# A hybrid decoder layer on eight cores: first projection by parts, three output banks, w_v splits and key norm powers moved, a 32-token pool halo

## The chip, the cores and the metric

The kernel runs on all 8 cores of one Trainium2 chip. Each core works on its own, without exchange: core c computes the 128 output tokens of block c and holds the input of the tokens up to them. The metric is the device time in microseconds of the slowest core. The profile shows one execution, on the slowest of its cores.

Engines: PE is TensorE (matmuls; PEld its weight loads), DVE is VectorE, ACT is ScalarE, POOL is GpSimd, SP is SyncE, which issues nearly all transfers.

## What is computed

One layer with three token mixers that read the same normed input through one projection, 1024 tokens of width 1024 in float32:

```python
h = rms_norm(x, norm_g)
(aq, ak, av, az, iq, ik, iw, pu, pz, gq, gk, gv, gg, gz) = split_columns(h @ w_in)
# A: 6 heads x 64, q and k normed per head; an indexer picks 256 keys per query
score = einsum(relu(iq @ ik.T), iw);  idx = top_k(causal(score), 256)
ya = attention(q, k[idx], v[idx]) * silu(az)
# B: per group g of 64 channels, window w in 2, 4, 8, 16
pooled = mean(pu over the last w tokens) - pu
yb = (pooled @ pool_w[g]) * pool_scale * silu(pz)
# C: gated linear attention, 4 heads, forget gate from gg
yc = rms_norm(gla(gq, gk, gv, glog)) * silu(gz)
out = x + concat(ya, yb, yc) @ w_out
```

The pool windows reach at most 15 tokens back, so a core needs a few tokens of the block before its own (the halo) for `pu`.

## The kernel before

A core's 1024 tokens are T = 8 tiles of 128; its own tile is OWN = 7, the tile before it HALO = 6. The contraction (D = 1024) runs over K = 8 chunks of 128 rows of `xT`, the transposed input. The order on every engine is written out by hand, one block of code for each, with semaphores between them.

**Split products.** Most projections are made of a high and a low part of either operand: `hi` is the value rounded to float32r, `lo` the rest, and `three` (L408) adds hi*hi, hi*lo and lo*hi in PSUM. The input is split by ACT (`hT_hi`, L863 and L868) and DVE (`hT_lo`, L1083 and L1091); DVE also adds the squares up (`sq_sum`, L1098). The weights are split by POOL (L1326 and L1327, `split`), those of the own tile by ACT (`own_hi`, L901) and POOL (`own_lo`, L1335). SP loads raw weights into a ring of RAW = 3 buffers: load i waits for the split of i - 3 (`w_ready`).

**First projection (L458).** Over chunks k, then tiles t: `bank[t]` gathers `w_a` (ik, gg, iw, ak: 468 columns) for all tiles. Chunk 0 arrives in FIRST = 4 pieces of 256 tokens, the others in halves of 512. In the middle of chunk 6 PE makes the sums of squares (L478) into the last bank; before tile 7 of chunk 6 it waits for DVE to read them (`rtmp`, `ms_ready`). POOL makes `rstd` from it, and ACT scales each bank into `a_tok` with it. In chunk 7, after tile 3, PE makes the indexer queries.

**Scores and search.** PE makes the indexer products, ACT their relu, DVE adds the four heads (`scores`, L1137, `dots_added`), then finds the 256th largest score by 31 rounds of a count (L1150). Inside the rounds DVE also sums the squares of the keys (`kss`, `ktmp`, after round SUM_AT) and scales keys (L1157) with `rk`, which POOL makes as a power, one instruction per tile (`key_norms`, L1361).

**Slots.** The rest of the projections runs in SLOTS = 16 slots s: slots 0 to 7 make `w_g` for tile s, 8 to 15 `w_v` for tile s - 8. Between and in the middle of the tiles' products PE makes the chunks m = 0 to 39 of the own tile's projection (`own_chunk`): two per slot up to slot 7, then three. Chunks 0 to 7 (aq) are plain fp32 matmuls of `hT_own`, which POOL makes at L1349; chunks 8 to 15 (pu and gq, 448 columns) are split products and have three more matmuls for the halo tile (256 columns, `bank[4]`); 16 to 31 are the gates, 32 to 39 gv. Chunk m waits for `own_lo` m. NORMS_IN says in which slot POOL makes which key norm powers. The halo result goes to `u_halo` (slot 8), `pooled` (slot 9) multiplies by `band` and `pool_map` (slot 13) by the pool weights.

**End.** After the slots come attention and the state of C, then the output projection `out` in `bank[2]` and `bank[3]` (512 columns each); DVE adds x in three parts (OUT_PARTS) as the banks end, and SP stores each part.

## Time and profile before

| | us |
|---|---|
| times of three runs | 219.71, 220.27, 237.16 |
| median | 220.27 |
| the profiled execution | 219.73 |
| its span, slowest core (4) | 218.0 |
| spans of the eight cores | 217.2 to 218.0 |
| PE busy in the span | 209.3 |
| DVE busy | 150.6 |
| POOL busy | 118.6 |
| ACT busy | 103.7 |

The span is the time from the first to the last instruction. The granted TensorE clock is 1.00 (the upper level, 2.4 GHz) in nearly all of it. Busy shares are averages over stages with different limits: where PE is busy throughout, a hole of another engine costs nothing, and where PE waits, the profile names who ended the wait. Matmuls overlap, so a row's duration is longer than its distance to the next row.

### The profile page before, as it was taken

To read this page: it belongs to the slowest core of one execution; us is meant where nothing else is said; L and a number is where in the kernel's file an instruction comes from. 1 tells how busy PE (TensorE), PEld (TensorE's weight loads), DVE (VectorE), ACT (ScalarE), POOL (GpSimd) and SP (SyncE) were. 2 spreads that over 40 slices of the span, in tenths; PEclk is the share of its full clock that TensorE was granted. 3 is DMA by queue.
4 is the path that set the end of the run, shared out by engine and by line. 5 is a ranking of instruction groups with operands and counts; after the bars stand their busy time and mean duration, and the time that the engine had idled before them with its cause. 6 is when DMAs were issued, how large, how long until landed. Compare 5 with 4: busy or idle time off the path is not lost.

```text
span 218.0 us, 3771 instructions; the slowest of 8 cores (217.2 to 218.0 us)
## 1 busy us (share of the span) xinstructions
PE 209.3 (96%) x1393; PEld 178.5 (82%) x1393; DVE 150.6 (69%) x308; ACT 103.7 (48%) x196; POOL 118.6 (54%) x121
## 2 busy tenths in 40 slices
PE   7989999999999999899999999999999999999994
PEld 5878888978687989799988899898878879987541
DVE  2299999657789999999999999994237372222102
ACT  5494484343545498553638437666082505220100
POOL 0289929578808299999989648796901000000200
PEclk9999999999999999999999999999999999999999
DMA  5899797304682315341343434236799999130002
GB/s 135 204 334 276 205 293 203 81 9 102 140 260 73 80 45 145 88 128 51 99 130 114 144 103 125 63 101 120 241 171 254 327 293 350 57 93 6 0 0 96
DMA packets 16434, 31.28 MB, mean 143 GB/s; under 512 B 2336, under 2 KB 8608, under 8 KB 16160
## 3 DMA queue, kind: packets, MB, share of 16 engines
q1 hardware_dynamic: 16272, 31.04, 50.4%
q8 instruction: 11, 0.18, 0.4%
q14 instruction: 7, 0.06, 0.1%
...
## 4 chain that ended last, share of the span: by engine, by line
PE 53%; DVE 17%; POOL 16%; issue 6%; DMA 3%; ACT 2%; SPq 1%; DVEq 0%; ACTq 0%; POOLq 0%
PE ps L410 8%; PE ps L745 8%; DVE sq_sum L1098 7%; PE ps L412 7%; PE ps L411 7%; POOL own_lo L1335 7%; PE ps L819 6%; POOL rk L1361 4%; DMA x_raw<-in_xT 3%; PE ps L640 3%; PE ps L726 3%; PE ps L710 2%; DVE relus L1150 2%; POOL nl L1366 2%; POOL nl L1375 2%
## 5 line engine op out<-in xcount | busy, mean ns | idle before, releaser
L1335 POOL TENSOR_TENSOR own_lo<-raw,own_hi 128x512 fp32r<-128x512 f32 (+2 forms) x32 | 43.2, 1366 | 10.5 <-ACT own_hi L901 10.0
L1150 DVE TENSOR_SCALAR_CACHE_REDUCE relus<-scores,cand 128x1024 uint8<-128x1024 f32 x32 | 40.6, 1269 | 0.0
L901 ACT ACTIVATE own_hi<-raw 128x512 fp32r<-128x512 f32 (+2 forms) x32 | 18.7, 592 | 17.5 <-DMA raw<-in_w_own 8.9
L410 PE MATMUL ps<-wa_hi,hT_hi 128*128 128x468 f32 x64 | 24.7, 387 | 1.0 <-DVE hT_lo L1091 0.6
L411 PE MATMUL ps<-wa_lo,hT_hi 128*128 128x468 f32 x64 | 24.3, 380 | 0.0
L412 PE MATMUL ps<-wa_hi,hT_lo 128*128 128x468 f32 x64 | 24.1, 376 | 0.0
L1434 POOL TENSOR_SCALAR gtmp<-gss 128x4 f32<-128x4 f32 x1 | 0.2, 193 | 40.2 <-ACT osq L1065 40.2
L410 PE MATMUL ps<-wg_hi,hT_hi 128*128 128x288 f32 x64 | 20.6, 322 | 0.3
L410 PE MATMUL ps<-wv_hi,hT_hi 128*128 128x288 f32 x64 | 18.9, 296 | 0.5 <-PE ps L412 0.3
L411 PE MATMUL ps<-wg_lo,hT_hi 128*128 128x288 f32 x64 | 18.9, 295 | 0.0
L411 PE MATMUL ps<-wv_lo,hT_hi 128*128 128x288 f32 x64 | 18.9, 295 | 0.0
L412 PE MATMUL ps<-wv_hi,hT_lo 128*128 128x288 f32 x64 | 18.9, 295 | 0.0
L412 PE MATMUL ps<-wg_hi,hT_lo 128*128 128x288 f32 x64 | 18.9, 295 | 0.0
L1098 DVE TENSOR_TENSOR sq_sum<-sq_sum,x_sq 128x512 f32<-128x512 f32 x14 | 18.0, 1288 | 0.0
L410 PE MATMUL ps<-own_hi,hT_hi 128*128 128x512 f32 (+3 forms) x40 | 15.2, 381 | 1.1 <-POOL own_lo L1335 1.1
L410 PEld LDWEIGHTS ps<-wa_hi,hT_hi 128*128 128x128 f32 x64 | 12.3, 192 | 4.0 <-POOL wa_lo L1327 1.0
L1091 DVE SCALAR_TENSOR_TENSOR hT_lo<-x_raw,norm_g,hT_hi 128x512 fp32r<-128x512 f32 x14 | 12.9, 924 | 2.5 <-ACT hT_hi L868 2.5
L412 PE MATMUL ps<-own_hi,hT_lo 128*128 128x512 f32 (+3 forms) x40 | 14.2, 356 | 0.0
L411 PE MATMUL ps<-own_lo,hT_hi 128*128 128x512 f32 (+3 forms) x40 | 14.2, 355 | 0.0
L410 PEld LDWEIGHTS ps<-wg_hi,hT_hi 128*128 128x128 f32 x64 | 12.0, 188 | 2.5 <-issue 1.8
L412 PEld LDWEIGHTS ps<-wa_hi,hT_lo 128*128 128x128 f32 x64 | 12.2, 190 | 1.6
L410 PEld LDWEIGHTS ps<-wv_hi,hT_hi 128*128 128x128 f32 x64 | 12.0, 188 | 1.7 <-issue 1.3
...
## 6 DMA issues: line engine op xcount, KB each, us to landing
...
```

Source lines behind the costliest of these rows:

```text
L410: mm(out, a_hi, b_hi, start=start, stop=False, **more)
L411: mm(out, a_hi, b_lo, start=False, stop=False, **more)
L412: return mm(out, a_lo, b_hi, start=False, stop=stop, **more)
L640: last = mm(bank[6 + hh][:, tiles(2 * i, 2)], qT[rows, p, :], kT[rows, p, tiles(4 * half + 2 * i, 2)], start=True, stop=True)
L745: last = mm(bank[2 * half + c // 2][:, (c % 2) * GKW:(c % 2 + 1) * GKW], xu[i % XRAW][:, tiles(c)], ed[:, t, :], start=(n == 0 and c % 2 = ...
L819: last = mm(bank[2 + half], turned, wo[:, k, cols], start=(k == 0), stop=(k == K - 1))
L901: run(own_hi[m % RING][:, 0:own_width(m)], raw[:, i % RAW, 0:own_width(m)], ACT.Copy).then_inc(own_rounded, 1)
L1091: vec.scalar_tensor_tensor(out=hT_lo[:, k, cols], in0=x_raw[:, i % 8, :], scalar=norm_g[:, k:k + 1], in1=hT_hi[:, k, cols].bitcast(F32), o ...
L1098: vec.tensor_tensor(sq_sum[:, cols], sq_sum[:, cols], x_sq[:, i % 2, :], ALU.add).then_inc(sq_added, 1)
L1150: link(vec.tensor_scalar(out=seen[:, 0:S], in0=scores[:, :], scalar1=threshold, scalar2=None, op0=op, op1=ALU.add, accum_out=cnt[:, :]))
L1335: gp.tensor_tensor(own_lo[m % RING][:, 0:width], raw[:, own_at(m) % RAW, 0:width], own_hi[m % RING][:, 0:width].bitcast(F32), ALU.subtract ...
L1361: gp.tensor_tensor(rk[:, cols], ktmp[:, cols], neghalf[:, cols], ALU.pow).then_inc(rk_ready, 1)
```

## The change

1. Chunks 0 and 1 of the first projection go by parts: for a pair of tiles (for the last four tiles in chunk 1) PE makes all hi*hi, then all hi*lo, then all lo*hi, each with its own wait. The first half of chunk 1 arrives in two pieces of 256 tokens.
2. PE's wait for `ms_ready` moves from tile 7 of chunk 6 to tile 7 of chunk 7; DVE waits for the last matmul of chunk 6 before it reads the sums.
3. POOL splits all of `w_v` ahead of `hT_own`; SP loads it ahead of `w_aq`. POOL's wait for `dots_added` goes.
4. SUM_AT goes from 2 to 1, and the powers from slots 1, 2, 3 and 5 (two each) to slots 1 (six) and 2 (two).
5. The halo is made for 32 tokens in slot 12 by plain fp32 matmuls of `h_halo` (POOL, slot 9) and `w_pu`, which ACT loads in four transfers in slots 8 to 11. Chunk k goes to the 32 PSUM rows of k % 4; the band table's second part has its 32 rows four times, so that the product with it also adds the four. `r_halo` holds the norm of those tokens four times, in four small transfers. `u_halo` moves to slot 13, `pooled` from slot 9 to 13, `pool_map` from 13 to 15.
6. The output goes to three banks of 512, 256 and 256 columns, with a matmul for each.

```diff
-PIECES += [(k, 512 * half, 512 * half + 512) for k in range(1, K) for half in range(2)]
-NORMS_IN = {1: (0, 1), 2: (2, 3), 3: (4, 5), 5: (6, 7)}
-SUM_AT = 2
+PIECES += [(1, 0, 256), (1, 256, 512), (1, 512, 1024)] + [(k, 512 * half, 512 * half + 512) for k in range(2, K) for half in range(2)]
+NORMS_IN = {1: (0, 1, 2, 3, 4, 5), 2: (6, 7)}
+SUM_AT = 1
...
@@ sync
-            load_to(shared_at(2, 5))
+            load_to(shared_at(2, K - 1) + 1)
...
+            sp.wait_ge(rstd_ready, 1)
+            for j in range(P // HB):
+                sp.dma_start(r_halo[HB * j:HB * (j + 1), :], rstd[P - HB:P, HALO:HALO + 1]).then_inc(halo_in, 16)
...
@@ tensor
+            def by_parts(k, first, end):
+
+                group = [(bank[t][:, 0:WA], hT_hi[:, k, tiles(t)], hT_lo[:, k, tiles(t)]) for t in range(first, end)]
+                if k == 0:
+                    pe.wait_ge(w0_rounded, 1)
+                    pe.wait_ge(hi_ready, first // 2 + 1)
+                else:
+                    pe.wait_ge(w_ready, k)
+                    pe.wait_ge(hi_ready, FIRST + first // 2 + 1 if first < 4 else pieces(3))
+                for out, h_hi, _ in group:
+                    mm(out, h_hi, wa_hi[:, k, :], start=(k == 0), stop=False)
                 if k == 0:
                     pe.wait_ge(w0_split, 1)
...
+                for out, h_hi, _ in group:
+                    mm(out, h_hi, wa_lo[:, k, :], start=False, stop=False)
+                pe.wait_ge(hT_ready, first // 2 + 1 if k == 0 else (FIRST + first // 2 + 1 if first < 4 else pieces(3)))
+                for out, _, h_lo in group:
+                    mm(out, h_lo, wa_hi[:, k, :], start=False, stop=False)
+
+            for t in range(0, T, 2):
+                by_parts(0, t, t + 2)
+            by_parts(1, 0, 2)
+            by_parts(1, 2, 4)
+            by_parts(1, 4, T)
+            for k in range(2, K):
+                pe.wait_ge(w_ready, k)
                 for t in range(T):
-                    if k == K - 2 and t == T - 1:
+                    if k == K - 1 and t == T - 1:
                         pe.wait_ge(ms_ready, 1)
...
-                if b == PG_:
-                    if k == 0:
-                        pe.wait_ge(z_kept, 3)
-                    last = three(bank[4][:, 0:PW], hT_hi[:, k, tiles(HALO)], hT_lo[:, k, tiles(HALO)],
-                                 hi[:, 0:PW], lo[:, 0:PW], k == 0, k == K - 1)
...
+            def halo():
+
+                pe.wait_ge(z_kept, 4)
+                pe.wait_ge(pu_in, 4 * 16)
+                pe.wait_ge(h_halo_ready, 1)
+                for k in range(K):
+                    rows = slice(HB * (k % 4), HB * (k % 4) + HB)
+                    last = mm(bank[4][rows, 0:PW], h_halo[:, k, :], w_pu[:, k, :], start=(k < 4), stop=(k >= 4))
+                last.then_inc(halo_made, 1)
...
@@ scalar
+                if 8 <= s <= 11:
+                    act.wait_ge(b_made, T)
+                    two = slice(2 * (s - 8), 2 * (s - 7))
+                    act.dma_start(w_pu[:, two, :], d["w_pu"][:, two, :]).then_inc(pu_in, 16)
...
-                if s == 10:
+                if s == 13:
+                    act.wait_ge(halo_made, 1)
+                    act.wait_ge(halo_in, 16 * (P // HB))
+                    run(u_halo[:, :], bank[4][:, 0:PW], ACT.Copy, scale=r_halo[:, :]).then_inc(halo_kept, 1)
+                if s == 14:
...
@@ vector
             dve.wait_ge(ss_made, 1)
+            dve.wait_ge(tile_added, 1)
...
-                vec.tensor_tensor(outb[:, first:end], bank[2 + n][:, first - 512 * n:end - 512 * n], x_own[:, first:end],
+            for part, (first, end) in enumerate(OUT_PARTS):
+                dve.wait_ge(out_made, part + 1)
+                vec.tensor_tensor(outb[:, first:end], bank[2 + part][:, 0:end - first], x_own[:, first:end],
...
@@ gpsimd
-            for i in range(2 * K, 2 * K + 4):
+            for i in range(2 * K, 3 * K):
                 split(i)
             pool.wait_ge(a_made, T)
...
-            pool.wait_ge(dots_added, IH)
-            for i in range(2 * K + 4, 3 * K):
-                split(i)
...
                 if s == 9:
+                    pool.wait_ge(b_made, T)
+                    late = slice(OWN * P - HB, OWN * P)
+                    gp.tensor_tensor(h_halo[:, :, :], hT_hi[:, :, late].bitcast(F32), hT_lo[:, :, late].bitcast(F32), ALU.add).then_inc(
+                        h_halo_ready, 1)
```

Instruction order, three places. First POOL, from `hT_own` to `own_lo` of chunk 13, before the change (`rk` are the key norm powers, `nl` the addition for the gates, `own_lo` the chunks 8, 9, ... in turn):

```order
L1349 TENSOR_TENSOR hT_own<-hT_hi,hT_lo 128x1024
...
L1355 TENSOR_TENSOR qgain<-qgain,kgain 128x64
L1361 TENSOR_TENSOR rk<-ktmp,neghalf 128x6 x2
L1335 TENSOR_TENSOR own_lo<-raw,own_hi 128x448
L1361 TENSOR_TENSOR rk<-ktmp,neghalf 128x6 x2
L1335 TENSOR_TENSOR own_lo<-raw,own_hi 128x448
L1375 TENSOR_TENSOR nl<-nl,sp_r 128x768
L1335 TENSOR_TENSOR own_lo<-raw,own_hi 128x448
L1361 TENSOR_TENSOR rk<-ktmp,neghalf 128x6 x2
L1335 TENSOR_TENSOR own_lo<-raw,own_hi 128x448 x3
```

And the same stretch of POOL in the changed kernel:

```order
L1413 TENSOR_TENSOR hT_own<-hT_hi,hT_lo 128x1024
L1416 TENSOR_TENSOR qgain<-qgain,kgain 128x64
L1422 TENSOR_TENSOR rk<-ktmp,neghalf 128x6 x6
L1399 TENSOR_TENSOR own_lo<-raw,own_hi 128x448
L1422 TENSOR_TENSOR rk<-ktmp,neghalf 128x6 x2
L1399 TENSOR_TENSOR own_lo<-raw,own_hi 128x448
L1436 TENSOR_TENSOR nl<-nl,sp_r 128x768
L1399 TENSOR_TENSOR own_lo<-raw,own_hi 128x448 x4
```

Six powers instead of two stand ahead of `own_lo` of chunk 8, eight instead of four ahead of chunk 9, and none behind; the four w_v splits that followed `hT_own` now stand ahead of it.

PE in slot 4, at own chunk 8, before the change (`own_hi,hT_hi 128x448` is the chunk, the rows of 256 columns are its halo):

```order
L410 MATMUL ps<-own_hi,hT_hi 128x448
L411 MATMUL ps<-own_lo,hT_hi 128x448
L412 MATMUL ps<-own_hi,hT_lo 128x448
L410 MATMUL ps<-own_hi,hT_hi 128x256
L411 MATMUL ps<-own_lo,hT_hi 128x256
L412 MATMUL ps<-own_hi,hT_lo 128x256
L410 MATMUL ps<-wg_hi,hT_hi 128x288
```

PE in the changed kernel, the same chunk and then the end of slot 12:

```order
L423 MATMUL ps<-own_hi,hT_hi 128x448
L424 MATMUL ps<-own_lo,hT_hi 128x448
L425 MATMUL ps<-own_hi,hT_lo 128x448
L423 MATMUL ps<-wg_hi,hT_hi 128x288
...
L611 MATMUL ps<-nl,const 128x192
L621 MATMUL ps<-w_pu,h_halo 32x256 x8
L423 MATMUL ps<-own_hi,hT_hi 128x512
```

The three halo matmuls are gone from each of the eight chunks, and eight matmuls with 32 output rows stand behind the suffix sums of slot 12.

## Rows read from the trace of the kernel before

**Rows 1.** The page, part 1: busy time, share and instructions of each engine.

```profile
PE 209.3 (96%) x1393; PEld 178.5 (82%) x1393; DVE 150.6 (69%) x308; ACT 103.7 (48%) x196; POOL 118.6 (54%) x121
```

**Rows 2.** Waits of PE: who waited for whom, us in total, times, longest.

```profile
PE ps L410 <- POOL own_lo L1335: 1.1, 2, 0.9
```

**Rows 3.** Timeline, first projection: start, us, engine line operation [idle before, releaser].

```profile
5.70 0.73 PE L410 MATMUL ps<-wa_hi,hT_hi 128*128 128x468 f32 x1
...
9.99 1.20 POOL L1327 TENSOR_TENSOR wa_lo<-raw,wa_hi 128x468 fp32r<-128x468 f32 x1
...
11.22 0.38 PE L412 MATMUL ps<-wa_hi,hT_lo 128*128 128x468 f32 x1
...
12.18 0.46 PE L410 MATMUL ps<-wa_hi,hT_hi 128*128 128x468 f32 x1 [0.58 <-DVE hT_lo L1091]
...
40.32 1.86 PE L478 MATMUL ps<-ones,sq_sum 128*128 128x1 f32 x16
...
44.66 0.48 PE L410 MATMUL ps<-wa_hi,hT_hi 128*128 128x468 f32 x1 [0.46 <-DVE rtmp L1103]
```

**Rows 4.** Timeline of DVE and POOL around the sums of squares.

```profile
38.89 1.29 DVE L1098 TENSOR_TENSOR sq_sum<-sq_sum,x_sq 128x512 f32<-128x512 f32 x1
42.23 2.29 DVE L1100 TENSOR_TENSOR wiq_lo<-w_iq,wiq_hi 128x2048 fp32r<-128x2048 f32 x1 [2.06 <-ACT wiq_hi L876]
...
44.75 1.66 POOL L1345 TENSOR_TENSOR rstd<-rtmp,neghalf 128x8 f32<-128x8 f32 x1 [3.41 <-DVE rtmp L1103]
```

**Rows 5.** Timeline, 50 to 66 us; last, landing times of w_aq's two transfers.

```profile
50.86 0.74 POOL L1326 TENSOR_SCALAR wv_hi<-raw 128x288 fp32r<-128x288 f32 x1
...
54.96 0.80 SPq L368 DMA_DIRECT2D w_aq<-in_w_own  x2
...
57.00 2.35 POOL L1349 TENSOR_TENSOR hT_own<-hT_hi,hT_lo 128x1024 f32<-128x1024 f32 x1
...
57.08 2.29 DVE L1131 TENSOR_SCALAR iw<-a_tok 128x4 f32<-128x4 f32 x1
...
62.96 2.68 DVE L1137 SCALAR_TENSOR_TENSOR scores<-relus_late,iw,scores 128x1024 f32<-128x1024 f32 x2 [0.82 <-ACT relus_late L907]
...
DMA to landing us min/median/max: 7.2/8.2/9.2
```

**Rows 6.** Timeline of DVE and POOL, key sums to own_lo of chunk 10.

```profile
69.39 1.27 DVE L1150 TENSOR_SCALAR_CACHE_REDUCE relus<-scores,cand 128x1024 uint8<-128x1024 f32 x1
...
71.21 1.27 DVE L1150 TENSOR_SCALAR_CACHE_REDUCE relus<-scores,cand 128x1024 uint8<-128x1024 f32 x1
...
74.75 0.19 DVE L1146 TENSOR_SCALAR ktmp<-kss 128x48 f32<-128x48 f32 x1
...
75.02 2.63 POOL L1361 TENSOR_TENSOR rk<-ktmp,neghalf 128x6 f32<-128x6 f32 x2 [3.85 <-DVE ktmp L1146]
...
82.41 1.85 POOL L1375 TENSOR_TENSOR nl<-nl,sp_r 128x768 f32<-128x768 f32 x1
84.22 1.48 POOL L1335 TENSOR_TENSOR own_lo<-raw,own_hi 128x448 fp32r<-128x448 f32 x1
```

**Rows 7.** Timeline of PE: own chunks 10 (and its halo), 11 and 19.

```profile
86.18 0.37 PE L410 MATMUL ps<-own_hi,hT_hi 128*128 128x448 f32 x1
...
86.80 0.28 PE L410 MATMUL ps<-own_hi,hT_hi 128*128 128x256 f32 x1
...
89.84 0.47 PE L410 MATMUL ps<-own_hi,hT_hi 128*128 128x448 f32 x1 [0.91 <-POOL own_lo L1335]
...
111.22 0.50 PE L410 MATMUL ps<-own_hi,hT_hi 128*128 128x512 f32 x1 [0.20 <-POOL own_lo L1335]
```

**Rows 8.** Timeline of PE: gate transposes with 32 output rows; own chunks 0 to 2.

```profile
62.22 0.65 PE L455 MATMUL ps<-const,a_tok 128*32 128x128 f32 x16
...
65.69 2.10 PE L498 MATMUL ps<-w_aq,hT_own 128*128 128x384 f32 x6
```

**Rows 9.** Timeline of DVE: the two additions behind the last matmul.

```profile
214.97 0.76 DVE L1310 TENSOR_TENSOR outb<-ps,x_own 128x256 f32<-128x256 f32 x2 [1.81 <-PE ps L819]
```

More of the change, by code:

```diff
@@ L36 @@
 GB = 32
+HB = 32
 TAU = 16.0
@@ L189, in program @@
         place([("w_aq", [P, K, AW], F32, W0 + 12288), ("hT_own", [P, K, P], F32, W0 + 24576)])
-        place([("gate", [P, D], F32, W1),
+        place([("gate", [P, D], F32, W1), ("w_pu", [P, K, PW], F32, W1 + 4096), ("h_halo", [P, K, HB], F32, W1 + 12288),
                ("ed", [P, T - 1, GKW], F32, ATOK),
@@ L217, in program @@
         v_ = placed
-        (w_aq, hT_own, hT_hi, hT_lo, wa_hi, wa_lo, wg_hi, wg_lo, wv_hi, wv_lo, raw, w_iq, wiq_hi, wiq_lo, ikT, iqT, relus_late,
+        (w_pu, h_halo, w_aq, hT_own, hT_hi, hT_lo, wa_hi, wa_lo, wg_hi, wg_lo, wv_hi, wv_lo, raw, w_iq, wiq_hi, wiq_lo, ikT, iqT, relus_late,
          a_tok, x_raw, x_sq, sq_sum, nl, gk, v_tok, kT, q_tok, qT, nlp, pscale, scores, relus, ggT,
@@ L223, in program @@
             v_[n] for n in (
-                "w_aq hT_own hT_hi hT_lo wa_hi wa_lo wg_hi wg_lo wv_hi wv_lo raw w_iq wiq_hi wiq_lo ikT iqT relus_late a_tok "
+                "w_pu h_halo w_aq hT_own hT_hi hT_lo wa_hi wa_lo wg_hi wg_lo wv_hi wv_lo raw w_iq wiq_hi wiq_lo ikT iqT relus_late a_tok "
                 "x_raw x_sq sq_sum nl gk v_tok kT q_tok qT nlp pscale scores relus ggT iq_tok ksq ksq_late sp_r "
@@ L812, in _, with out @@
             last.then_inc(s0_made, 1)
-            def out(first, end, half):
-                cols = slice(512 * half, 512 * half + 512)
+            def out(first, end, part):
+                cols = slice(*OUT_PARTS[part])
                 for k in range(first, end):
@@ L818, in out @@
                     turned = mix[:, tiles(k)] if k < PAIRS else mixT[:, k, :]
-                    last = mm(bank[2 + half], turned, wo[:, k, cols], start=(k == 0), stop=(k == K - 1))
+                    last = mm(bank[2 + part][:, 0:cols.stop - cols.start], turned, wo[:, k, cols], start=(k == 0), stop=(k == K - 1))
                 return last
@@ L841, in _ @@
             out(0, 3, 1)
+            out(0, 3, 2)
             pe.wait_ge(mix_c, 1)
```

67 lines of the change are left out of this document (43 added, 24 removed).

## The prediction

> **What bounds the kernel now.** I read the engine line first: TensorE (PE) is busy for 209.3 of 218.0 us [rows 1], so the span is its work plus a few holes, and what the change is worth is PE time removed, PE holes closed and PE holes opened. The list of waits comes second: the one that bears on the diff most is PE's 1.1 us for `own_lo`, which GpSimd (POOL) makes [rows 2]. Then the timelines around the places of the diff. POOL's rows from 75 us on follow one another without a hole [rows 6], and its products are used soon after they are ready. The profiled execution took 219.73 us, 1.73 more than its span; the sum below is made on the span and 1.73 added. The median of the runs shown, 220.27, lies 0.5 above that execution.
>
> **First part of the first projection.** PE starts on real work at 5.70 us without an idle time before it, since the warm-up matmuls have just ended [rows 3], so letting it begin before `w0_split` gives at most 0.1; I take 0. At 12.18 PE stands 0.58 us for `hT_lo` of chunk 1 (0.75 against the pitch of 0.21, from the matmul at 11.22) [rows 3]. In the new order the hi*hi and hi*lo products of tiles 0 and 1 go first and the chunk-1 piece is half as long, and `wa_lo` of chunk 1 ends at 9.99 + 1.20 = 11.19, before PE wants it at 11.22 + 0.21 = 11.43: this hole goes, -0.7. But PE then reaches the sums of squares at 39.6 instead of 40.32 [rows 3], while VectorE (DVE), which has no hole in this stretch, delivers the last `sq_sum` at 38.89 + 1.29 = 40.18 [rows 4]. Half a piece lands perhaps 0.3 us earlier, so PE waits there to about 39.9: 0.4 of the 0.7 remain. Next, the wait for `rtmp` before 44.66 (0.46, some 0.6 with the drain, as at chunk 1) [rows 3] moves to the last tile of chunk 7 and vanishes, as DVE reads the sums at 44.2 to 44.5 either way, behind `wiq_lo` [rows 4]. PE at the index queries is then 1.0 to 1.1 us ahead; it cannot be more, since they wait for `a_tok`, which waits for POOL's `rstd` (1.66 us) [rows 4]. Credit so far: **-1.1**.
>
> **w_v split ahead of hT_own.** Before, POOL made four w_v splits, then `hT_own` at 57.00 (2.35 us), then sat until `dots_added` at 62.96 + 2.68 = 65.64, then came four more splits [rows 5]. Now all eight splits run first; four took from 50.86 to 57.00 with their loads, so the next four end near 62.8 and `hT_own` follows, then at the earliest, at 66 at the latest if DVE's products come between. `w_aq` is loaded behind the last w_v on the SyncE queue, three loads later, near 58.2 instead of 54.96; it took 7.2 us to its first landing [rows 5], so 65.4. PE used both at 65.69 before [rows 8], and would at 64.6 with the credit. It may lose the credit here, and more. The sum doesn't depend on this, as the next paragraph shows. What matters is when DVE finishes the four `scores` products, since the key norms follow. They are 1.1 us earlier by PE's credit in their last input (62.96 before), but share their time with POOL: at 57.08 a four-element DVE operation lasted 2.29 us, as long as `hT_own` [rows 5]. Bounds for the end of `scores`: 65.2 (0.4 earlier than 65.64) and 66.8 (blocked once for a whole `hT_own` less overlap). I take 65.9, nearer the middle since at least one of the splits will meet a product.
> The Trainium skill ("SBUF — State Buffer", section Who interferes with whom) says that a DVE instruction with two SBUF inputs and a GpSimd instruction that reads SBUF exclude each other for a whole instruction. By it the upper bound would be the likelier one, 0.9 us above what I take; the 2.29 us row agrees with it.
>
> **Key norm powers moved up.** The centre of the forecast. Before, `ktmp` was ready at 74.94, then POOL ran 2 powers (1.3 us each), `own_lo` 8, 2 powers, `own_lo` 9 (until 82.41), the gate addition, `own_lo` 10 (ready 85.70), 2 powers, `own_lo` 11 [rows 6]. PE used 10 at 86.18, and stood 0.91 for 11 [rows 7]. Now 6 powers stand ahead of 8 and 2 more ahead of 9. The key sums are one search round earlier (the counts of two rounds start at 69.39 and 71.21, so 1.82 us [rows 6]). With `scores` ending at 65.9, `ktmp` is at 65.9 + 9.30 - 1.82 = 73.4. Then six powers 7.9, own_lo 8 at 82.4; two powers 2.6 and 1.15, own_lo 9 at 86.2; the gate addition and own_lo 10, 3.25, at **89.4**. PE would be ready for chunk 10 at 86.18 - 1.1 - 0.7 = 84.4. So a stall of some 5 us, spread over chunks 8, 9 and 10, swallows everything gained before it, the late `hT_own` too.
> After chunk 10 POOL has no powers left: own_lo 11, 12 and 13 follow by 93.4, and 19 by 109.3, each before PE wants it.
>
> **Halo.** In each of the eight chunks, three matmuls of 256 columns follow three of 448 (86.80 after 86.18, 0.62 for the three); at 256/448 of that they cost 0.36 per chunk, 2.9 us in all [rows 7]; these 24 go. From chunk 10 to 11 PE took 89.84 - 86.18 = 3.66, less the wait and its drain (1.05) and 0.36, 2.25; from chunk 11 to chunk 19 it took 111.22 - 89.84 = 21.38 before [rows 7], now less 5 x 0.36 and less the 0.20 wait, 19.4. So chunk 19 is at 89.4 + 2.25 + 19.4 = 111.1, against 111.22: **-0.1**. All the gain of 1.1 + 2.9 + 1.1 (waits for own_lo) is gone there.
> The eight new fp32 matmuls (32 tokens x 256 columns, four side by side) are on no row. Nearest: eight of 32 x 128 took 0.65 us with the last one's drain [rows 8]; twice the columns, 1.1 to 1.3. Other bound: three whole-array fp32 matmuls of 384 columns took 2.1 us [rows 8], 0.45 for 256, so 3.6 if they don't overlap. I take **+1.1**, as they have the shape of the former.
> The Trainium skill ("TensorE: Matmul & The Clock Gate", Part 3) gives for column packing a span of about one matmul plus a few ns; by that it would be two times 0.45, 0.9 us, 0.2 less than I take.
> `h_halo` (POOL, 256 elements, at most 0.8) delays own_lo 23, but POOL has no powers of the keys left by then and PE didn't wait for it before; `w_pu` is issued four slots ahead of its use on ScalarE's queue; `r_halo`, four tiny transfers, is issued near 60 us; `pooled` and `pool_map` move as they are, and VectorE uses their product only after the last slot. Priced 0 with those covers; if halo and u_halo came late, PE would stop in slot 13, up to 1 us.
>
> **Output in three banks.** Before, two additions follow the last matmul (0.76 us), then issue and landing. Now only the last 256 columns' addition does, 0.42: **-0.35** [rows 9]. Eight 512-column matmuls become sixteen of 256, the same columns; start-up of eight more, 0 to 0.3, I take **+0.1**.
>
> **Sum.** -0.1 + 1.1 - 0.35 + 0.1 = +0.75 on 217.98, so 218.7, and **220.4** as a time; with `scores` at its two bounds (0.7 earlier, 0.9 later) 219.7 to 221.3. Against the median shown: no change.
>
> **Rivals.**
> A, PE keeps its gain (faster). PE's own sum is -1.1 - 2.9 - 1.1 + 1.1 - 0.35 + 0.1 = -4.25, 215.5. It needs own_lo 10 by 84.4, 5 us before what the POOL rows add up to; powers that overlap, or key sums 2 to 3 us earlier, would give half, 217.5. For it: PE is the bound on 96% of the span. Against: POOL's rows leave no hole [rows 6]. It decides where own_lo 10 is ready before 87.0.
> B, the halo matmuls run one after another (slower than before). 3.6 in place of 1.1: 222.8. It decides when the eight take over 2 us. Against: [rows 8] shows them overlapping, though there all stream one matrix; PE's other side-by-side matmuls with different streams don't seem slower.
> C, `scores` blocked for long: DVE at 66.8 or later and PE short of `hT_own` or `w_aq` by over 3 us, beyond what the stall at chunk 10 covers: 221.3 to 222.
> D, the hole at 12.18 doesn't close since the split piece lands late: no effect on the time, for the same reason as all gains before chunk 8.
>
> **How the numbers follow.** Forecast (219.4 to 221.3, its own range) 0.58; A 0.20 (a quarter of it full, the rest half); B 0.08; C 0.14. Range 217.6 to 221.9: it leaves out A's full gain and part of its half, and B. Two per cent, about what a measurement of this kernel can tell from no change, is 4.4 us: faster 0.07, slower 0.02, within 0.91.
>
> **What would show it.** No wait at chunk 1 and at `rtmp`, a short one at the sums of squares; `hT_own` after 62; six powers from about 73; PE waiting for own_lo at chunks 8, 9 and 10, some 4 to 5 us together, none at 11; the eight halo matmuls about 1.1 us near 139; one addition behind the last matmul. If the waits for own_lo sum to under 2.5 us, or `ktmp` comes before 71.5, the forecast is wrong towards A.

## Result and the profile after

The changed kernel is slower: the ratio to the kernel before is 1.022, 95% interval 1.015 to 1.030, which is 225.1 us against 220.2. Whether it is slower by more than 2% the interval leaves open. I had forecast 220.4. In some executions, of the kernel before too, some cores run at a lower clock to the end or one die falls more than 1% behind; these slow executions are left out of ratios and median times (except in e5, e9, e10 and e12, where cores fell in every one), which leaves four of the seven of the changed kernel, 223.4 to 225.8 us, without the profiled one.

The profiled execution took 228.96 us, so its core 5 is further behind than is usual. The spans of its cores and their mean granted clocks, three of the eight:

```profile
core 2: 224.3 us, clock 0.977
...
core 5: 227.2 us, clock 0.962
core 6: 219.6 us, clock 1.000
```

Before, the eight cores lay within 0.8 us. Here the slowest is 7.6 us behind the one at full clock; in the four others it is 2.7 to 4.4 us behind the first core. The clock column goes with the span. So two questions have to be kept apart: what a core takes at full clock, and what falls of the clock add. The first column takes the cores of all executions whose mean clock was 0.998 or more; in the last, a fall is a mean clock under 0.998:

| kernel | full-clock cores, median span | slowest core, median | cores with a fall |
|---|---|---|---|
| before | 217.7 | 218.5 | 22 of 552 |
| after | 219.6 | 223.55 | 25 of 32 |

The time is the slowest span and some 1.75 us. Of the 5.05 us between the slowest cores, 1.9 are there at full clock and 3.15 are spread that has been added. I had forecast 0.75 and nothing.

**Work and waits at full clock.** Waits of PE on core 6 of the changed kernel (who waited for whom, us, times, longest), where [rows 2] stood before:

```profile
PE ps L532 <- POOL hT_own L1413: 3.3, 1, 3.3
PE ps L423 <- POOL own_lo L1399: 1.3, 2, 0.8
PE ps L431 <- DVE nl L1135: 1.3, 1, 1.3
PE ps L481 <- POOL wa_lo L1391: 0.8, 1, 0.8
```

The first is new and the longest wait of the kernel; on the eight cores it is 2.6 to 3.7. The second stands at chunks 19 and 23, none of it at chunks 8 to 10. The third is the start. The timeline of the same core (start, us, engine line operation, idle before) shows where it comes from, against [rows 5, 6, 7]:

```profile
60.68 1.40 POOL L1390 TENSOR_SCALAR wv_hi<-raw 128x288 fp32r<-128x288 f32 x1
62.17 0.81 POOL L1391 TENSOR_TENSOR wv_lo<-raw,wv_hi 128x288 fp32r<-128x288 f32 x1
62.26 3.19 DVE L1202 SCALAR_TENSOR_TENSOR scores<-relus_late,iw,scores 128x1024 f32<-128x1024 f32 x2 [0.46 <-ACT relus_late L958]
62.94 1.41 POOL L1390 TENSOR_SCALAR wv_hi<-raw 128x288 fp32r<-128x288 f32 x1
64.44 1.66 POOL L1391 TENSOR_TENSOR wv_lo<-raw,wv_hi 128x288 fp32r<-128x288 f32 x1
...
66.06 2.35 POOL L1413 TENSOR_TENSOR hT_own<-hT_hi,hT_lo 128x1024 f32<-128x1024 f32 x1
...
68.47 2.20 PE L532 MATMUL ps<-w_aq,hT_own 128*128 128x384 f32 x6 [3.32 <-POOL hT_own L1413]
...
73.00 2.64 POOL L1422 TENSOR_TENSOR rk<-ktmp,neghalf 128x6 f32<-128x6 f32 x2 [4.31 <-DVE ktmp L1211]
74.31 6.49 POOL L1422 TENSOR_TENSOR rk<-ktmp,neghalf 128x6 f32<-128x6 f32 x5
79.79 1.04 ACT L952 ACTIVATE own_hi<-raw 128x448 fp32r<-128x448 f32 x2
80.77 1.15 POOL L1399 TENSOR_TENSOR own_lo<-raw,own_hi 128x448 fp32r<-128x448 f32 x1
...
88.60 0.47 PE L423 MATMUL ps<-own_hi,hT_hi 128*128 128x448 f32 x1
...
110.66 0.50 PE L423 MATMUL ps<-own_hi,hT_hi 128*128 128x512 f32 x1 [0.55 <-POOL own_lo L1399]
...
115.69 0.73 POOL L1452 TENSOR_TENSOR h_halo<-hT_hi,hT_lo 128x256 f32<-128x256 f32 x1
...
119.73 0.50 PE L423 MATMUL ps<-own_hi,hT_hi 128*128 128x512 f32 x1 [0.78 <-POOL own_lo L1399]
...
138.94 1.07 PE L621 MATMUL ps<-w_pu,h_halo 128*32 128x256 f32 x16
```

Beside DVE's two products w_v splits take up to 1.40 and 1.66 us instead of 0.43 and 0.80, so hT_own starts at 66.06, at the latest bound that I had given. The products themselves take 3.19 us for two, 2.68 before, and end at 65.45 (62.26 + 3.19; forecast 65.9). The six powers run as forecast (73.0 to 80.8), chunk 10 is at 88.60 (forecast 89.4), chunk 19 at 110.66 (forecast 111.1). At chunk 10 PE had come to 88.33 by its own work behind the late hT_own, so only 0.3 us of that time is a stall. ScalarE's `own_hi` of chunk 8, which GpSimd needs for own_lo 8, comes late too: it starts at 79.79, against 76.78 on core 1 of e10, where hT_own is not late. Behind chunk 19, a wait of 0.78 at chunk 23 was not in the sum: GpSimd made h_halo and the powers of the queries ahead of that own_lo.

**The clock.** The engines in stretches on core 5, and then on core 6 (columns: length, busy us of PE, its weight loads, DVE, ScalarE and GpSimd with instructions, granted clock, DMA share, GB/s):

```profile
66.00:70.00 4.00, 3.42 (x37) 2.99 (x29) 3.33 (x3) 1.64 (x4) 3.83 (x5) 1.00 1.00 354
70.00:74.00 4.00, 0.87 (x2) 0.57 (x3) 3.76 (x12) 1.66 (x3) 3.35 (x3) 0.80 0.45 142
74.00:78.00 4.00, 4.00 (x14) 2.01 (x16) 3.86 (x8) 0.00 (x0) 0.85 (x1) 0.50 0.00 0
78.00:82.00 4.00, 4.00 (x22) 2.96 (x19) 3.76 (x12) 0.88 (x2) 4.00 (x4) 0.50 0.00 0
```

```profile
66.00:70.00 4.00, 1.53 (x5) 1.01 (x6) 3.76 (x12) 1.51 (x3) 2.69 (x3) 1.00 0.94 323
70.00:74.00 4.00, 4.00 (x35) 2.96 (x34) 3.86 (x8) 0.88 (x2) 1.00 (x1) 1.00 0.05 17
74.00:78.00 4.00, 4.00 (x27) 3.47 (x26) 3.76 (x13) 2.26 (x5) 4.00 (x4) 1.00 0.00 0
```

Core 5 stood for 3.7 us and then ran at 0.50, which is 1.2 GHz, for some ten: from 74 to 78 it did 14 matmuls where core 6 did 27, with the same busy time (the two are not at the same place of the program). All cores but core 6 show a stretch of this kind behind the wait. Cores 2 and 5 show a second one, from 42 to 49 us, behind a wait of 1.1 to 1.3 us for the last sq_sum. Before, no core had one in its profiled execution. Falls are not a matter of this execution alone: 25 of the 32 cores in the table have one, though a mean clock doesn't say where. The Trainium skill ("TensorE: Matmul & The Clock Gate", Part 1: The HAM clock gate) has an idle TensorE lose its full clock; the two fences agree for core 5, and core 6, which stood for 3.3 us and lost nothing, shows that it isn't certain.

### The profile page after: what moved, and what is told of

It is laid out like the page before. It is cut to its first block, busy times and chain, and to the rows that moved or that the text cites. A ratio compares the mean times of both kernels' runs of the same rounds, so it can differ in the third digit from the quotient of the medians.

```text
span 227.2 us, 3806 instructions; the slowest of 8 cores (219.6 to 227.2 us)
## 1 busy us (share of the span) xinstructions
PE 214.9 (95%) x1401; PEld 183.0 (81%) x1401; DVE 147.3 (65%) x309; ACT 103.3 (45%) x197; POOL 121.0 (53%) x122
## 4 chain that ended last, share of the span: by engine, by line
PE 51%; POOL 21%; DVE 10%; DMA 7%; issue 7%; ACT 2%; SPq 1%; ACTq 0%; POOLq 0%; DVEq 0%
DVE sq_sum L1162 7%; PE ps L788 7%; PE ps L423 6%; PE ps L862 6%; POOL own_lo L1399 6%; PE ps L425 6%; PE ps L424 6%; PE ps L532 3%; DMA x_raw<-in_xT 3%; POOL wv_lo L1391 3%; PE ps L680 3%; PE ps L769 3%; PE ps L753 2%; DMA raw<-in_w_own 2%; POOL wv_hi L1390 2%
## 5 line engine op out<-in xcount | busy, mean ns | idle before, releaser
L1399 POOL TENSOR_TENSOR own_lo<-raw,own_hi 128x512 fp32r<-128x512 f32 (+2 forms) x32 | 41.6, 1314 | 17.6 <-ACT own_hi L952 17.2
L423 PE MATMUL ps<-wa_hi,hT_hi 128*128 128x468 f32 x48 | 19.4, 405 | 0.0
L424 PE MATMUL ps<-wa_lo,hT_hi 128*128 128x468 f32 x48 | 18.9, 394 | 0.0
L425 PE MATMUL ps<-wa_hi,hT_lo 128*128 128x468 f32 x48 | 18.8, 392 | 0.0
L1293 DVE CUSTOM_DVE_ANT_0 prob<-ps,valid 128x512 f32<-128x512 f32 x8 | 5.2, 689 | 14.6 <-PE ps L680 14.6
L424 PEld LDWEIGHTS ps<-wg_lo,hT_hi 128*128 128x128 f32 x64 | 12.6, 196 | 0.8 <-issue 0.3
L423 PE MATMUL ps<-own_hi,hT_hi 128*128 128x512 f32 (+2 forms) x32 | 13.0, 405 | 0.3 <-POOL own_lo L1399 0.2
L922 ACT ACTIVATE x_sq<-x_raw 128x512 f32<-128x512 f32 x14 | 8.8, 629 | 9.6 <-DVE sq_sum L1162 9.6
L1422 POOL TENSOR_TENSOR rk<-ktmp,neghalf 128x6 f32<-128x6 f32 x8 | 10.8, 1369 | 3.8 <-DVE ktmp L1211 3.8
L425 PEld LDWEIGHTS ps<-wg_hi,hT_lo 128*128 128x128 f32 x64 | 12.4, 195 | 0.0
```

What stands on the lines that cost most here:

```text
L423: mm(out, a_hi, b_hi, start=start, stop=False, **more)
L424: mm(out, a_hi, b_lo, start=False, stop=False, **more)
L425: return mm(out, a_lo, b_hi, start=False, stop=stop, **more)
L922: run(sq_sum[:, cols] if k == 0 else x_sq[:, i % 2, :], x_raw[:, i % 8, :], ACT.Square).then_inc(x_squared, 1)
L1399: gp.tensor_tensor(own_lo[m % RING][:, 0:width], raw[:, own_at(m) % RAW, 0:width], own_hi[m % RING][:, 0:width].bitcast(F32), ALU.subtract ...
L1422: gp.tensor_tensor(rk[:, cols], ktmp[:, cols], neghalf[:, cols], ALU.pow).then_inc(rk_ready, 1)
```

## Experiments

Theory T1 says that the waits make the clock fall and that these falls are the slowdown; T2 that the six powers ahead of own_lo 8 cost; T3 that the splits beside the scores do; T4 that GpSimd's order sets the pace up to chunk 19 and gives back what PE gains. Each ratio is to the kernel before, run beside it.

**e1, the w_v order undone** (part 3 of the change, on the changed kernel)

```diff
-            load_to(shared_at(2, K - 1) + 1)
+            load_to(shared_at(2, 5))
-            for i in range(2 * K, 3 * K):
+            for i in range(2 * K, 2 * K + 4):
                 split(i)
...
+            pool.wait_ge(dots_added, IH)
+            for i in range(2 * K + 4, 3 * K):
+                split(i)
```

> The changed kernel with one part undone: hT_own again after four of the eight w_v splits, the other four after the scores, and w_aq loaded ahead of the last w_v chunks. Theory T1 (the time after comes from the lower granted clock that follows PE's new 2.6 to 3.7 us wait for hT_own): no wait for hT_own, no stretch at half the clock from 68 to 78 us on any core; the cores whose sums of squares are in time end near 218.5 to 219.5, since the own_lo stall then returns in parts (some 3 us at chunks 8 to 10), and the time is 220 to 223 (cores with a late sq_sum keep their own fall of the clock at 42 us), 3 us or more below the changed kernel. Rival T2 (the six key norm powers ahead of own_lo 8 are what costs): the time stays within 1 us of the changed kernel's 225, with PE waiting for own_lo. Rival T3 (GpSimd's splits beside DVE's scores slow both, the wait is a symptom): scores end before 65 us and PE is faster, but the granted clock would not differ from the changed kernel's.

Measured 1.014 (1.009 to 1.019), 223.6. No wait for hT_own, no fall at 68 us on any profiled core; six falls in 40 over the executions. Full-clock cores 219.9, against 219.6 with the late hT_own: at full clock the own_lo stall did mask it. Here it stands where I had forecast it: core 4 waits 0.95, 1.21 and 0.76 us at chunks 8, 9 and 10. The slowest core is 1.75 us better, 221.8; the intervals of the two ratios overlap, the counts of falls (6 of 40, 25 of 32) do not come near each other. So T1 for this part, but only for a third of the loss. T3 falls as the main cause, since nothing is gained at full clock; T2 is taken up by e3; and 1.9 us or more at full clock are still there.

**e2, the wait filled** (on the changed kernel)

```diff
                 if b == AQ:
+                    if k == 0:
+                        for _ in range(12):
+                            mm(bank[2][:, 0:WB], hT_hi[:, 0, tiles(OWN)], wg_hi[:, 0, :], start=True, stop=True)
                     pe.wait_ge(h_own_ready, 1)
```

> The changed kernel with twelve matmuls of 448 columns, whose results are overwritten, put ahead of PE's wait for hT_own: 12 x 0.21 = 2.5 us of TensorE work in place of an idle wait; nothing else is moved and hT_own is as late as before. T1: the granted clock stays at 1.0 (2.4 GHz) from 66 to 78 us on most cores, PE is at the search products and chunk 8 at the same time as on the changed kernel's undisturbed core (83.9 us), and the time falls by 2 to 4 us to 221 to 223. T2 and T3: no change, 225 (within 0.5), as the added work only fills the wait and GpSimd and DVE run as before.

The matmuls have 288 columns, not 448 as the expectation says, and took 1.74 us. Measured 1.016 (1.013 to 1.020), 224.2. Core 4, twelve matmuls and the wait that is left:

```profile
66.09 1.74 PE L532 MATMUL ps<-wg_hi,hT_hi 128*128 128x288 f32 x12
...
69.10 1.24 PE L535 MATMUL ps<-w_aq,hT_own 128*128 128x384 f32 x3 [1.27 <-POOL hT_own L1416]
```

Core 3 waited for the other thing that part 3 moves, the load of w_aq:

```profile
69.43 3.63 PE L535 MATMUL ps<-w_aq,hT_own 128*128 128x384 f32 x6 [2.62 <-DMA w_aq<-in_w_own]
```

The fill was too short to close the wait: 1.3 to 2.2 us of it are left on the other cores. Behind this wait two of the eight profiled cores have a fall (core 3 and core 7), where seven had one, with hT_own as late; over the executions 20 falls in 48 against 25 in 32. The slowest core is 1 us better although the full-clock cores are 0.6 worse (220.2). Waiting and clock are thus two prices. The late split and the late load were not run apart; in the profiled changed kernel hT_own ended the wait on all eight cores.

**e3, powers back at their slots** (part 4 undone, on the changed kernel)

```diff
-NORMS_IN = {1: (0, 1, 2, 3, 4, 5), 2: (6, 7)}
-SUM_AT = 1
+NORMS_IN = {1: (0, 1), 2: (2, 3), 3: (4, 5), 5: (6, 7)}
+SUM_AT = 2
```

> The changed kernel with the sums and powers of the key norms back at their slots of before (sums one search round later; two powers in each of slots 1, 2, 3 and 5). The hT_own wait stays. T1: PE waits for hT_own as long, the clock falls as often, and the time is within 1 us of the changed kernel's (224 to 226), by at most 1.5 us better, as the own_lo waits that are left sum to some 1.3 us. T2: own_lo 8 is ready 5 us earlier and the time falls by 3 us or more.

Measured 1.043 (1.039 to 1.048), 230.4: both expectations missed. PE waits 2.8 to 3.7 us for hT_own and 2.7 to 4.0 for own_lo; full-clock cores are at 222.6. So T2 falls: beside the late hT_own the powers are the part that helps, worth 3.0 us at full clock. GpSimd's row on core 5 shows why:

```profile
80.91 1.16 POOL L1399 TENSOR_TENSOR own_lo<-raw,own_hi 128x448 fp32r<-128x448 f32 x1 [3.49 <-ACT own_hi L952]
```

With two powers ahead of own_lo 8 GpSimd stands for 3.49 us until the late own_hi 8 is there, and the other six powers come behind it. In the changed kernel six powers fill that hole (own_lo 8 at 80.77, without a wait).

**e4, the w_v order alone** (the same edit as in e1, the other way, on the kernel before)

> The kernel before with one part of the change alone: all eight w_v splits ahead of hT_own, and w_aq loaded behind the last w_v chunk. T1: PE waits 1.5 to 2.5 us for hT_own (it comes there 0.8 to 1.1 us later than in the changed kernel), the granted clock falls to half in the stretch from 68 to 76 us on part of the cores, and the time rises by 2 to 4 us, to 222 to 224. T2: no change, 220, since the own_lo stall of before (1.1 us) only shrinks. T3: up to 1 us slower at full clock.

Measured 1.023 (1.018 to 1.028), 226.2. One part alone gives as much as the whole change: full-clock cores 220.5 (2.8 more), slowest 224.4, 27 falls in 40. Core 0 waited 3.7 us, core 3 2.6:

```profile
66.00:70.00 4.00, 0.55 (x1) 0.50 (x2) 3.76 (x12) 1.98 (x3) 3.59 (x4) 0.79 0.91 279
70.00:74.00 4.00, 4.00 (x10) 1.76 (x12) 3.79 (x10) 0.00 (x0) 0.00 (x0) 0.50 0.27 102
74.00:78.00 4.00, 4.00 (x25) 3.02 (x21) 3.86 (x9) 0.88 (x2) 2.63 (x2) 0.50 0.00 0
```

```profile
70.00:74.00 4.00, 4.00 (x34) 2.96 (x34) 3.79 (x10) 0.87 (x2) 0.00 (x0) 1.00 0.12 45
```

**e5, the halo alone** (part 5 on the kernel before) **and e12, the same with h_halo made behind the powers of the queries**

```diff
-                if s == 9:
-                    pool.wait_ge(b_made, T)
...
                 for t in NORMS_IN.get(s, ()):
                     key_norms(t)
+                if s == 10:
+                    pool.wait_ge(b_made, T)
...
```

> The kernel before with the halo part alone. It removes 24 matmuls (2.9 us) and adds eight (1.07). Theory T4 (GpSimd's own_lo operations set the pace once PE is ahead of them): PE runs 0.36 us per chunk ahead from chunk 8 on, so the 0.91 us wait at chunk 11 grows to about 1.8, and the wait at chunk 23 behind h_halo and the queries' powers appears (0.9); net 217.6 - 2.9 + 1.1 + 0.9 + 0.9 + 0.3 = 217.9 at full clock, so 219.5 to 220.5 for the time, the same as before. T1 (clock only): as no wait is over 2 us, the clock stays at 1.0 on all cores and the time falls by 1.5 us or more, to 218.7 or less.

> The kernel before with the halo part alone, h_halo made in slot 10 behind the queries' powers in place of slot 9. T4: the wait at chunk 23 goes (0.7), chunk 19 stays at 110.9 with its wait of 1.3, and the full-clock cores end 0.7 us ahead of those of the halo part as it is (220.5), near 219.8, still 1.8 above before: the halo part alone is a loss, since 24 matmuls go from where GpSimd sets the pace and eight are added where PE does. T1: its full-clock cores end as before, 218, and the loss is in falls of the clock alone.

Full-clock cores 220.6 and 219.75, against 217.7. In e5 chunk 19 is at 110.97 on core 0 (110.88 before), where it waited 1.28 us: all of the 2.9 us that go is given back to GpSimd's pace up to there. Then the wait at chunk 23 (0.73 with its drain), the eight matmuls (1.23 with theirs), and 0.3 for pooled and pool_map in later slots, where pool_map now waits for a drain. e12 takes the wait at chunk 23 away, worth 0.85. So the halo part is a loss of 2 to 3 us by itself. Neither has a ratio, since in each of their 14 executions cores fell to 0.81 to the end (238.8 and 238.7 us), in the profiled ones from 94.5 us on; see e15.

**e6, the first projection alone** (parts 1 and 2 on the kernel before)

> The kernel before with the first projection's parts alone (chunk 0 and 1 by parts, three pieces of chunk 1, the wait for the mean squares one chunk later). T1: PE reaches the sums of squares ahead of DVE's last sq_sum on some cores, waits 0.4 to 1.3 us, and on those the granted clock falls to half from 42 to 48 us, which costs them 3 to 4 us: slowest core 219.5 to 221.5, time 221 to 223, while the undisturbed cores end 0 to 0.8 us ahead of before. T4: the gain of 0.1 to 1.1 us at the index queries is waited away at own_lo 11, the clock stays at 1.0 and the time is 219.5 to 220.4.

Measured 1.0005 (0.9975 to 1.0035), 220.3. Full-clock cores 217.6, eight falls in 96, so T1's price for this part was too high. Core 0 is at the index queries 0.49 us earlier and at its last addition 0.50 earlier; core 6 waits 0.65 for sq_sum, is there 0.76 later and at its last addition 0.7 later. Nothing is waited away, against T4 as I had put it; the parts give or take half a us, core by core.

**e7 and e8, the powers spread** over the slots (e7: e1 with this; e8: the halo and output parts on the kernel before with this)

```diff
+NORMS_IN = {1: (0, 1), 2: (2,), 3: (3,), 4: (4,), 5: (5,), 6: (6,), 7: (7,)}
+SUM_AT = 2
```

> The changed kernel with the order of w_v splits and hT_own undone and, instead of six key norm powers ahead of own_lo 8, the sums of before and two powers in slot 1 and one each in slots 2 to 7. T4: the 3.9 us of own_lo waits at chunks 8 to 10 fall to under 1.5, so a full-clock core ends 2 to 3 us ahead of that kernel with the powers moved up (219.7), near 217.2, and the time is 219 to 221 (some cores keep the wait and the fall of the clock at the sums of squares). T1: the own_lo waits did no harm to the clock, so the time stays at 223.6.

> The kernel before with the halo and output parts, and the key norm powers spread: two in slot 1, one each in slots 2 to 7. Nothing of the first projection, of the w_v order and of the sums. T4: own_lo 10 and 11 come 1.3 and 2.6 us earlier, the wait at chunk 11 (0.91) goes: 217.6 - 2.9 - 1.0 + 1.1 + 0.9 (chunk 23) + 0.3 - 0.35 = 215.7 at full clock, time 217.4 to 218.4, 0.9 to 1.3% faster than before. If the clock falls on some core all the same, 219 or more. T1 alone gives the same clock, and the time of before less 1.8 at most (218.5).

Measured 1.012 (1.007 to 1.017) and 1.013 (1.009 to 1.017). Chunk 11 no longer waits, as T4 says, but the powers in slots 6 and 7 now stand ahead of own_lo 19: PE waits 2.63 us there on core 6 of e8, and 38 of 40 cores have a fall (40 of 48 in e7), in the profiled executions near 110 us on six and four of the eight. The stall had moved, and my expectations had not looked so far down GpSimd's row.

**e9 and e10, the room ahead of slot 0 used** (e9: before with the halo and output parts; e10: with the first projection's parts too; both with h_halo late)

```diff
+NORMS_IN = {1: (0, 1), 2: (2, 3), 3: (4, 5), 5: (6, 7)}
+SUM_AT = 1
+            pool.wait_ge(dots_added, 1)
+            gp.tensor_scalar(valid[:, :], valid[:, :], NEGM, 1.0, ALU.add, ALU.mult).then_inc(valid_moved, 1)
...
             for s in range(SLOTS):
...
-                if s == 7:
-
-                    pool.wait_ge(dots_added, 1)
-                    gp.tensor_scalar(valid[:, :], valid[:, :], NEGM, 1.0, ALU.add, ALU.mult).then_inc(valid_moved, 1)
```

> The kernel before with the halo and output parts, the key sums one search round earlier, the powers two each in slots 1, 2, 3 and 5 as before, the 1.24 us operation on valid moved from slot 7 into GpSimd's idle 3.8 us ahead of slot 0, and h_halo made in slot 10, behind the queries' powers. Theory T4 (GpSimd without a hole from 74.3 to 106.5 us sets when chunk 19 is reached): GpSimd starts 1.8 us earlier and has 1.2 us less to do, so chunk 19 comes 2 to 3 us earlier (108 to 109 us), the wait at chunk 23 (0.6 to 0.9) is gone; at full clock 218.0 - 2.5 + 1.2 + 0.3 - 0.4 = 216.6, time 218.5 to 219.5, 0.5 to 1% under before. Rival T5 (a kernel with the halo part meets another limit, raw loads or own_hi, when PE is ahead): chunk 19 stays at 110.5 to 111, full clock 219.5, time 221 to 222.

> The same kernel with the first projection's parts as well. T4: another 0.4 us at most at full clock, as GpSimd's start at the key sums follows the scores, so the time is within 0.5 us of the one without them. If the sums of squares are waited for by more than 1 us on some core, the clock falls there and the time is 1 to 3 us longer.

Full-clock cores 219.0 and 218.7; 0.81 again in all 13 executions (237.8 and 237.4 us). Both missed. The ratios of e9 and e10, 1.079 and 1.081, are this clock. GpSimd's timeline in e10, core 1, says why chunk 11 still waited 1.6 us:

```profile
73.07 2.63 POOL L1428 TENSOR_TENSOR rk<-ktmp,neghalf 128x6 f32<-128x6 f32 x2 [0.91 <-DVE ktmp L1211]
77.43 1.15 POOL L1399 TENSOR_TENSOR own_lo<-raw,own_hi 128x448 fp32r<-128x448 f32 x1 [1.73 <-ACT own_hi L952]
```

own_lo 8 can't start before own_hi 8, at 77.4. Two powers ahead of it leave 1.73 us unused. Six make it late by 2.8 us (e1, core 4: own_lo 8 at 80.17); three fit. In the changed kernel six cost little there only because own_hi 8 was late too.

**e11, the output alone** (part 6)

> The kernel before with the output in three banks alone. All theories: 0.35 us less behind the last matmul, 0 to 0.1 more for eight more matmuls: 220.0, which is the same as before within the interval; no fall of the clock.

Measured 0.998 (0.996 to 0.999): 0.5 us less (0.2 to 0.8). As forecast.

**e13 and e14, three powers ahead of own_lo 8** (e10 and e9 with this line)

```diff
+NORMS_IN = {1: (0, 1, 2), 2: (3,), 3: (4,), 4: (5,), 5: (6,), 6: (7,)}
```

> The kernel with all parts but the w_v order, valid moved early, h_halo in slot 10, and the powers placed so that three stand ahead of own_lo 8 (where GpSimd waited 1.7 us for own_hi 8) and one each in slots 2 to 6. T4 (GpSimd's order sets the pace): own_lo 11 is ready at 87.0, before PE wants it at 87.9, so the waits of 1.6 and 0.2 go: a full-clock core that ended at 217.6 to 218.7 ends at 216.0 to 217.0. T6 (the 0.81 clock follows a wait that all cores have together at chunk 11): no 0.81 stretch, the time is 217.8 to 219, 0.5 to 1% under before. T7 (the 0.81 clock comes with TensorE's denser work in the halo kernels, whatever the waits): 0.81 from 94 us on, 237 us.

> The same without the first projection's parts. T4: full-clock cores at 216.3 to 217.5, as these parts gave 0.3 at most. T6: time 218 to 219.5; T7: 237.

Measured 0.995 (0.993 to 0.998), 218.8, and 0.9975 (0.995 to 1.000), 219.1: e13 is the first kernel with the halo part that beats the one before. Full-clock cores 215.8 and 216.3. e13, core 0, GpSimd and PE's longest waits:

```profile
73.01 3.92 POOL L1428 TENSOR_TENSOR rk<-ktmp,neghalf 128x6 f32<-128x6 f32 x3 [0.87 <-DVE ktmp L1211]
77.38 1.16 POOL L1399 TENSOR_TENSOR own_lo<-raw,own_hi 128x448 fp32r<-128x448 f32 x1 [0.44 <-ACT own_hi L952]
```

```profile
PE ps L431 <- DVE nl L1135: 1.3, 1, 1.3
PE ps L423 <- POOL own_lo L1399: 0.7, 2, 0.4
```

From e10 to e13 one table line changes, and the full-clock cores gain 2.9 us. The halo part is worth its matmuls only when GpSimd keeps up.

**e15, the wait at chunk 11 filled** (e12 with twelve matmuls)

```diff
+                if m == 11:
+                    pe.wait_ge(z_kept, 3)
+                    for _ in range(12):
+                        mm(bank[4][:, 0:WB], hT_hi[:, 0, tiles(OWN)], wg_hi[:, 0, :], start=True, stop=True)
                 pe.wait_ge(w_ready, own_at(m))
```

> The halo part alone with h_halo in slot 10, and twelve matmuls of 288 columns (12 x 0.13 = 1.6 us) whose results are overwritten, ahead of PE's wait for own_lo 11 (1.2 us there). T6: the clock stays at 1.0 past 94.5 us on all cores, the time is 221 to 222 in place of 238.7. T7: as TensorE is denser still, 0.81 from 94.5 us on and 238 to 239 us. On the full-clock cores 219.2 to 220.3 either way.

Measured 1.014 (1.011 to 1.017), 222.8. Core 2 of e12, then of e15, before and behind the wait:

```profile
88.00:90.00 2.00, 0.39 (x3) 0.25 (x2) 1.93 (x6) 1.04 (x2) 2.00 (x3) 1.00 0.06 22
90.00:94.00 4.00, 4.00 (x28) 3.90 (x28) 3.83 (x10) 2.79 (x5) 4.00 (x4) 1.00 0.64 132
94.00:98.00 4.00, 4.00 (x27) 3.92 (x26) 3.79 (x12) 2.61 (x6) 4.00 (x5) 0.84 0.34 116
98.00:102.00 4.00, 3.85 (x25) 3.46 (x24) 3.83 (x11) 1.20 (x3) 3.83 (x6) 0.81 0.24 66
```

```profile
88.00:90.00 2.00, 1.92 (x14) 1.66 (x13) 1.93 (x6) 1.55 (x2) 2.00 (x2) 1.00 0.00 0
90.00:94.00 4.00, 4.00 (x30) 3.94 (x29) 3.86 (x10) 2.93 (x7) 4.00 (x5) 1.00 0.64 160
94.00:98.00 4.00, 4.00 (x29) 3.92 (x29) 3.79 (x12) 2.08 (x5) 4.00 (x4) 1.00 0.28 88
```

With more work for TensorE the 0.81 stretch is gone from all six executions; T7 falls. Not every common wait brings it: the eight cores of e15 wait 1.0 to 1.3 us at chunk 19 and none goes to 0.81.

**e16, a longer wait in the kernel before**

```diff
-NORMS_IN = {1: (0, 1), 2: (2, 3), 3: (4, 5), 5: (6, 7)}
+NORMS_IN = {1: (0, 1), 2: (2, 3), 3: (4, 5, 6), 5: (7,)}
```

> The kernel before with one edit: the power of the key norm of tile 6 in slot 3 in place of slot 5, so own_lo 11 is 1.3 us later and PE's wait at chunk 11 grows from 0.5 to 0.9 us to 1.8 to 2.2. T6: the granted clock goes to 0.81 from 94 to 95 us on, on one or both dies in most executions, 235 us or more. T7: no 0.81; the wait costs at most 1.3, of which the cover at chunk 19 gives back 0.2 to 1: 220.5 to 221.5. T1: on a core where the wait is over 2 us the clock may fall to half for some us: 222 to 224.

Measured 1.010 (1.008 to 1.012), 222.2. PE waits 2.2 us at chunk 11 on six cores and 1.8 on two. No 0.81 (T6 as I had put it falls: the wait alone isn't enough); instead 32 falls to 0.50 in 48 cores. Core 0 and core 2, the same wait, the clock column differs:

```profile
90.00:92.00 2.00, 1.70 (x9) 1.66 (x10) 1.97 (x5) 0.28 (x1) 2.00 (x3) 0.81 0.31 89
92.00:94.00 2.00, 2.00 (x10) 2.00 (x10) 1.86 (x7) 0.00 (x0) 2.00 (x2) 0.50 0.51 150
```

```profile
90.00:92.00 2.00, 0.79 (x4) 0.75 (x5) 1.90 (x7) 1.09 (x2) 2.00 (x3) 1.00 0.00 0
92.00:94.00 2.00, 2.00 (x17) 2.00 (x16) 1.90 (x6) 0.00 (x0) 2.00 (x3) 1.00 0.64 131
```

Full-clock cores lose 0.8 us, the slowest 1.95. This is the cleanest price of a wait: some 0.8 for its length, 1.1 more for the clock.

**e17, the sums of squares three tiles later, and e18, the w_v order put into e13**

```diff
-                    if k == K - 2 and t == T // 2 - 1:
+                    if k == K - 2 and t == T - 2:
```

> The best kernel so far with the eight one-column matmuls of the sums of squares behind tile 6 of chunk 6 in place of tile 3, 1.9 us later on TensorE. T1: no wait for sq_sum, no fall of the clock at 42 us on any core; slowest core 216.5 to 217 in place of 217.1, time 218.2 to 218.8, at most 0.5 us less. If the falls at 42 us come from the one-column matmuls themselves and not from the wait, they stay as frequent.

> The best kernel so far with the one part put back that it lacks: all eight w_v splits ahead of hT_own, w_aq loaded behind them. T1: PE waits 2.6 to 3.7 us for hT_own, the clock falls to half at 68 us on most cores, full-clock cores end 2 to 3 us later (218 to 219) and the slowest core another 3 later: time 222 to 224. My forecast's view that what follows masks the late hT_own would give at most 0.5 us more, as here no own_lo stall follows that could mask it only if GpSimd's order, not PE, sets chunk 19; then 216 to 216.5 at full clock.

e17: 0.995 (0.992 to 0.998), as e13. None of 64 cores has a fall any more, against 13 of 80, so those falls came with the sums of squares in their old place. Whether the wait or the eight one-column matmuls behind it bring them is not shown, as the edit moves both: core 0 of e1 had a fall behind a wait of 0.17 us, core 3 of e13 none behind 0.82. The full-clock cores are at 216.7, 0.9 later, with own_lo waits of 0.7 to 1.8 us (0.3 to 1.2 in e13; why they grew was not followed up), and the slowest is no better. e18: 1.027 (1.023 to 1.030). Full-clock cores 219.5, 3.7 more than e13; slowest 225.0, 7.9 more; 28 falls in 32. Where no own_lo stall stands behind it, the late hT_own costs its whole wait and the falls on top.

## Why the prediction was wrong

The step that failed: of the w_v order I wrote that PE "may lose the credit here, and more. The sum doesn't depend on this". For a core at full clock that held: e1 against the changed kernel is 219.9 against 219.6. But the mask covers time, not the clock. The idle 2.6 to 3.7 us came at a place where none had been; behind it seven of the eight profiled cores ran a stretch at 1.2 GHz, and 25 of 32 cores have a fall somewhere. With eight cores and the time of the slowest, one unlucky core is enough. e1 takes 1.75 us off the slowest core by undoing this part; e4 gives as much as the whole slowdown by it alone; e18 shows 7.9 us. I had priced C, the nearest rival, at 221.3 to 222 by the wait only.

Point by point:
- First projection: PE starts as early as before; the hole at chunk 1 did not close, as wa_lo was 0.8 us late there instead of hT_lo (D, in another guise); the wait at rtmp went. The index queries start at 47.13 on core 6 (47.24 before on the same core). My -1.1 was too large; in e6 it is between -0.5 and +0.8. The bound that I had named was nearer than I had put it: `rstd` starts at 44.74 (44.56 before), and PE, there at 46.7, waits for `a_tok` until 47.13. The wait at the sums of squares, which I priced by its length, cost cores 2 and 5 a fall of the clock.
- `scores`: 65.45 against 65.9. The row of 2.29 us, which the prediction says agrees with the Trainium skill ("SBUF — State Buffer", Who interferes with whom) on instructions with two SBUF inputs, is of an operation with one; of the two engines here it was mostly GpSimd that was held (1.40 in place of 0.43), while DVE lost 0.5 us on two products.
- Powers: GpSimd's row came within 0.8 us of the forecast at own_lo 10 (89.4, was 88.60), but that PE came there at the same time was luck, since the late hT_own and not the stall had held it. That the gain up to chunk 19 is all given back was right (-0.1 forecast; on core 6 +0.13, 110.53 to 110.66), and e5 shows the same without the powers. The stall stood at hT_own; of the 4 to 5 us at chunks 8 to 10 only 0.3 was there, and the 1.3 us of waits for own_lo came at chunks 19 and 23. In e1, without the late hT_own, the stall is there (2.9 us, and the drains). My test "under 2.5, then towards A" would have pointed the wrong way.
- Halo: eight matmuls 1.07, forecast 1.1; 0.15 more for a drain. "Priced 0" for h_halo was wrong: 0.78 at chunk 23 (0.9 with its drain), since the powers of the queries stand there, 1.34, which I had not counted with it. Moving pooled and pool_map cost 0.3.
- Output: -0.35 forecast, -0.5 (-0.8 to -0.2) in e11.
- Sum at full clock: forecast 0.75 more than before, measured 1.9; chunk 23, the moved pool work and the drain account for it. The spread of the slowest core, 3.15, was not in the sum at all.
- What stays open: of that 3.15, e1 takes 2.0 away; the rest is not tied to a cause. In e1 full-clock cores also lie 3 us apart, with waits at chunk 1 and chunk 23 of different length (0.5 to 1.4 us at chunk 23 on cores 4 and 2).
